# The token modulation of an expert-choice mixture on one engine instead of two

### Which function is being tuned?

```python
def modulate(x, shift, scale):
    return x * (1 + scale) + shift

vx = modulate(rms_norm(new_hx, norm2_g), sh2x, sc2x)
...
vals, idx = lax.top_k(jnp.swapaxes(probs, 1, 2), cap)      # cap = 128, 16 experts
xg = u[bidx, idx]                                          # (16, 128, 1024)
hid = silu(einsum('becd,edf->becf', xg, w_e_gate)) * einsum('becd,edf->becf', xg, w_e_up)
y = einsum('becf,efd->becd', hid, w_e_down) * vals[..., None]
return zeros_like(u).at[bidx, idx].add(y)
```

### What was edited?

ScalarE modulates all eight feature blocks, and VectorE none. VectorE makes the tail of the tokens, `x_tail`, behind the last down-weight tail (d3) instead of ahead of it. The semaphore step for VectorE's modulation, and the waits for it, are gone.

```diff
-        v_x = Steps(ctx, nc, "e_v_x", ["mod", "tail"])
+        v_x = Steps(ctx, nc, "e_v_x", ["tail"])
...
                 if known(x + 1, 1, NE):
                     wait(pe, act_x, x + 1, "mod")
-                    wait(pe, v_x, x + 1, "mod")
                 turn(ps_t, hid).then_inc(pe_ht.sem, 1)
...
                 wait(act, v_x, x - 1, "tail")
-                for k in range(KT // 2):
+                for k in range(KT):
                     last = act.activation(xm[:, k, :], ps_t[:, k, :], ACT.Identity, scale=scale2[:, k:k + 1], bias=shift2[:, k:k + 1])
                 last.then_inc(act_x.sem, 1)
                 act.wait_ge(act_x.sem, act_x.after(x, "mod"))
-                act.wait_ge(v_x.sem, v_x.after(x, "mod"))
                 act.activation(x_head[:], xm[:], ACT.Copy).then_inc(act_x.sem, 1)
...
             def tokens(x):
-                v.wait_ge(pe_xt.sem, pe_xt.after(x, "xt"))
-                v.wait_ge(act_x.sem, act_x.after(x - 1, "head"))
-                wait(v, v_x, x - 1, "tail")
-                for k in range(KT // 2, KT):
-                    last = v.tensor_scalar(xm[:, k, :], ps_t[:, k, :], scale2[:, k:k + 1], shift2[:, k:k + 1], ALU.mult, ALU.add)
-                last.then_inc(v_x.sem, 1)
                 v.wait_ge(act_x.sem, act_x.after(x, "head"))
                 v.tensor_tensor(x_tail[:], xm[:], x_head[:].bitcast(F32), ALU.subtract).then_inc(v_x.sem, 1)
...
                     if name == "d2":
                         if gu:
                             gated(e)
-                        if known(e + 1, 1, NE):
-                            tokens(e + 1)
+                if known(e + 1, 1, NE):
+                    tokens(e + 1)
```

### What did one profiled run look like?

How to read it: one execution, slowest core, us unless ns; L and a number is a source line. 1 busy time by engine, 2 the same in 40 slices (tenths; PEclk the granted TensorE clock), 3 DMA queues, 4 the chain that set the end, 5 groups by cost and what they waited for, 6 DMA issues and landing times. The chain is left out here.

```text
span 2042.1 us, 28034 instructions
## 1 busy us (share of the span) xinstructions
PE 1801.0 (88%) x10467; PEld 1492.2 (73%) x10467; DVE 1306.7 (64%) x1416; ACT 755.7 (37%) x915; POOL 653.9 (32%) x389
## 2 busy tenths in 40 slices
PE   4979999999999999999977997971899999999992
PEld 3758777878787878878765875851788788787871
DVE  3770025474646556474626885386799999999984
ACT  3201102132222323132322003533577777777762
POOL 2333343152442424151524430005024243332423
PEclk8989989999999999999998998985899999999996
DMA  7312221010110101010108763324899999999995
GB/s 258 131 65 94 94 65 42 17 46 15 46 43 19 51 26 41 21 46 15 63 37 273 243 225 136 124 85 173 310 363 386 382 388 379 389 374 393 379 324 196
DMA packets 172988, 344.98 MB, mean 169 GB/s; under 512 B 9127, under 2 KB 99980, under 8 KB 172814
## 3 DMA queue, kind: packets, MB, share of 16 engines
q1 hardware_dynamic: 160692, 304.38, 40.9%
q0 software_dynamic: 4608, 16.78, 3.2%
q10 hardware_dynamic: 7642, 23.20, 3.1%
HBM read 308.68 MB, written 35.65 MB: 169 GB/s over the span
## 5 line engine op out<-in xcount | busy, mean ns | idle before, releaser
L2069 DVE TENSOR_TENSOR e_w_tail<-e_w_raw,e_w_head 128x2048 fp32r<-128x2048 f32 x122 | 272.5, 2286 | 8.7 <-ACT e_w_head L1982 8.7
L1982 ACT ACTIVATE e_w_head<-e_w_raw 128x2048 fp32r<-128x2048 f32 x128 | 236.3, 1903 | 16.0 <-DMA e_w_raw<-in_w_e_gate 8.6
L86 PE MATMUL h_ps_z<-ux_head,h_w_head 128*128 128x512 f32 (+1 forms) x560 | 209.6, 374 | 0.0
L88 PE MATMUL h_ps_z<-ux_head,h_w_tail 128*128 128x512 f32 (+1 forms) x560 | 204.8, 366 | 0.0
L87 PE MATMUL h_ps_z<-ux_tail,h_w_head 128*128 128x512 f32 (+1 forms) x560 | 204.8, 366 | 0.0
L1891 POOL TENSOR_TENSOR e_settled<-e_zero_u 128x1 uint32<-128x1 uint32 x16 | 122.6, 7665 | 234.1 <-DVE e_rows L2108 234.1
L86 PE MATMUL h_ps_z<-ux_head,first_head 128*128 128x512 f32 (+1 forms) x352 | 136.6, 388 | 19.4 <-POOL h_w_tail L751 14.5
L2074 DVE TENSOR_TENSOR e_w_tail<-e_w_raw,e_w_head 128x2048 fp32r<-128x2048 f32 x64 | 143.7, 2290 | 8.1 <-ACT e_w_head L1988 8.1
L749 POOL TENSOR_TENSOR h_w_head<-h_w_raw,h_zeros 128x512 fp32r<-128x512 f32 x54 | 58.5, 1083 | 257.4 <-PE h_ps_z L88 254.0
L88 PE MATMUL h_ps_z<-ux_head,first_tail 128*128 128x512 f32 (+1 forms) x352 | 132.5, 376 | 0.0
L87 PE MATMUL h_ps_z<-ux_tail,first_head 128*128 128x512 f32 (+1 forms) x352 | 132.4, 376 | 0.0
(11 more groups left out here) (295 smaller groups left out, 4378.5 us busy)
## 6 DMA issues: line engine op xcount, KB each, us to landing
e_w_raw<-in_w_e_gate SPq DMA_DIRECT2D x64, 1024.0 KB, 9.5
e_w_raw<-in_w_e_up SPq DMA_DIRECT2D x64, 1024.0 KB, 7.1
e_w_raw<-in_w_e_down SPq DMA_DIRECT2D x64, 1024.0 KB, 6.8
m_w_mod<-in_w_mod SPq DMA_DIRECT2D x16, 1024.0 KB, 5.6
h_w_raw<-in_w_in SPq DMA_DIRECT2D x54, 256.0 KB, 2.9
first_raw<-in_w_in SPq DMA_DIRECT2D x36, 256.0 KB, 2.8
wmod<-in_w_mod SPq DMA_DIRECT2D x8, 1024.0 KB, 9.7
m_gate<-scr_gates SPq DMA_DIRECT2D x16, 512.0 KB, 4.5
```

The lines of the kernel that those rows point to most:

```text
L86: pe.matmul(out, w[0], x[0], start=start, stop=False)
L88: return pe.matmul(out, w[1], x[0], start=False, stop=stop)
L1982: act.activation(w_head[:, n % SPLIT], w_raw[:, n % RAW], ACT.Copy).then_inc(act_gu.sem, 1)
L2069: v.tensor_tensor(w_tail[:, n % SPLIT], w_raw[:, n % RAW], w_head[:, n % SPLIT].bitcast(F32), ALU.subtract).then_inc(v_gu.sem, 1)
```

### How long did it take before?

| | |
|---|---|
| time, median of 3 runs | 2046.54 us (2046.49 to 2047.37) |
| profiled execution, its own time | 2043.88 us |
| its span | 2042.1 us |
| PE (TensorE matmul) busy over the span | 1801.0 us, 88% |
| DVE (VectorE) busy | 1306.7 us, 64% |
| ACT (ScalarE) busy | 755.7 us, 37% |
| one 35 us stretch of the expert stage (1650 to 1685 us) | PE 34.25, DVE 33.23, ACT 25.75 us busy, granted clock 1.00, DMA share 1.02 |
| modulation on ACT, one block | 457 ns (median of 64) |
| modulation on DVE, one block | 409 ns (median of 64) |

### Did it help?

The edit hardly moved the run time (+0.19%).

The changed kernel takes 2048.82 us (median of 12 runs, 2046.52 to 2051.49), against 2046.14 us for the kernel before on the same chips (12 runs). The ratio is 1.0019, with a 95% interval of 1.0011 to 1.0028: slower by about 3.9 us (2.3 to 5.7). The medians alone lie 2.7 us apart and the means 4.0 us, so the sign is surer than the size. The ratio is still inside the band of 0.2% that counted as "same", but its interval lies wholly above 1: a small loss but a real one.

The account below looks back on a forecast made before the run. The prediction took TensorE to bound the expert stage. Steady iterations -1.3 us, expert 0 +1.4 us and expert 1 -0.6 us summed to -0.5 us: 2046.0 us, no change, range 2042.5 to 2050.5.

Parts of the forecast that it names:

- its way to a slower kernel: Steady iterations: tail of g3 pays the whole shift, each loses about 0.45 us, some 2053.5 us in all; slower 0.15.
- The tokens of expert 1 gain 0.6 us: Start of the expert stage: the tokens of expert 1 were to gain 0.6 us, a term of the sum.
- Expert 2 was counted among the steady ones, at -0.1 us: Expert 2: taken as one of 14 steady iterations, each leaving TensorE 0.1 us ahead, -1.3 us together.
- Expert 0, +1.4 us: Start: expert 0's tokens are modulated with TensorE waiting; four extra blocks on ScalarE cost 1.4 us once.
- The faster chain in a steady iteration: Steady iteration: token head and head of d3 come 0.6 us earlier; TensorE's gap shrinks from 0.75 to about 0.15 us.
- The price of the moved token tail: Steady iteration: VectorE's g0, g1, g2 move +0.55 us; a new TensorE gap of about 0.5 us opens at g3.
- What bounded the kernel before: Expert stage: TensorE bounds it, its only steady gap 0.75 us ahead of d3, traced to ScalarE's wait for VectorE's modulation.
- the 0.7 us of slack on TensorE at g3: Steady iteration before: the tail of g3 was done at 1677.32, and TensorE took it at 1678.02, 0.7 us of slack.
- The forecast of the changed kernel's loop: Steady iteration after: TensorE leaves the new gap at g3 only 0.1 us ahead of the old times.
- The prediction's sum: Whole kernel: -1.3 us steady, +1.4 us at the start, -0.6 us for expert 1, together -0.5 us.

### Why was the prediction wrong?

It forecast no change, 2046.0 us, with 2042.5 to 2050.5 as its range. The time, 2048.82 us, lies in the range, but the kernel became slower by 0.19% (0.11% to 0.28%), an interval wholly above zero. Nor did the loss come where the prediction had put its way to a slower kernel, in every steady iteration. **The main cause is the start of the expert stage: experts 0, 1 and 2 take 3.59 us more, and the steady loop, which was to pay for them, wins 0.39 us in all.** With the change applied to experts 3 to 15 alone the kernel took 2044.90 us, a ratio of 0.9999 (0.9990 to 1.0008). With it applied to experts 0 to 2 alone it took 2052.57 us, a ratio of 1.0034 (1.0021 to 1.0048); some of those 7 us are a longer spell at the low clock and a hand-over between the two orders that the changed kernel doesn't have.

In the points below, g0 to g3 are the four pieces of an expert's gate weights, and d3 is the last piece of the down weights, which comes just ahead of them. The head and the tail are the two parts into which ScalarE and VectorE split each piece, and the tokens too. An iteration is the time from the modulation of one expert's tokens to that of the next.

- **"The tokens of expert 1 gain 0.6 us": the step that failed.** They lose 0.82 us. The step took ScalarE's wait of 2.08 us for VectorE from a steady iteration and used it for all experts. But that wait was VectorE's backlog, and at the start there is none. Before, for expert 1, VectorE's half began 0.26 us after ScalarE's, and ScalarE waited 0.21 us for it. Taking all eight blocks moves the token head from 1.71 to 2.93 us after the start of the modulation, 1.22 us later. TensorE was waiting for what follows the token head, the head and then the tail of g0: its first gate product of expert 1 comes 1.22 us later too. Some 0.4 us of that came back through the clock. After the wait TensorE ran at the low one of its two levels, 1.2 GHz, for 5.2 us, where it had been 6.0 us before. Expert 1 in the kernel before (its modulation starts at 1448.02 us) and in the changed kernel (1451.70 us):

```profile
1448.28 1.36 DVE L2092 TENSOR_SCALAR e_xm<-e_ps_turn,scale,shift 128x128 f32<-128x128 f32 x4
1449.73 1.06 ACT L2004 ACTIVATE e_x_head<-e_xm 128x1024 fp32r<-128x1024 f32 x1 [0.21 <-DVE e_xm L2092]
1455.06 0.77 PE L86 MATMUL e_ps_gate<-e_w_head,e_x_head 128*128 128x512 f32 x1 [4.21 <-DVE e_w_tail L2069]
```

```profile
1454.63 1.06 ACT L2002 ACTIVATE e_x_head<-e_xm 128x1024 fp32r<-128x1024 f32 x1
1459.96 0.77 PE L86 MATMUL e_ps_gate<-e_w_head,e_x_head 128*128 128x512 f32 x1 [3.48 <-DVE e_w_tail L2067]
```

- **Expert 2 was counted among the steady ones, at -0.1 us.** It lost 0.94 us. ScalarE had waited 1.00 us for VectorE there, and four more modulations cost more than that, so VectorE came to d3 0.42 us later (5.83 us after the start of the modulation instead of 5.41); then the moved tail came on top. Changing one thing at a time splits the loss: this iteration takes 34.52 us before, 34.90 with the modulation alone moved, 35.06 with the token tail alone moved, 35.46 with both. Two rows of the kernel before (modulation from 1480.85 us) and one of the changed kernel (from 1485.35 us):

```profile
1483.35 1.06 ACT L2004 ACTIVATE e_x_head<-e_xm 128x1024 fp32r<-128x1024 f32 x1 [1.00 <-DVE e_xm L2092]
1486.26 2.29 DVE L2074 TENSOR_TENSOR e_w_tail<-e_w_raw,e_w_head 128x2048 fp32r<-128x2048 f32 x1 [0.58 <-ACT e_w_head L1988]
```

```profile
1491.18 2.29 DVE L2072 TENSOR_TENSOR e_w_tail<-e_w_raw,e_w_head 128x2048 fp32r<-128x2048 f32 x1 [4.69 <-ACT e_w_head L1987]
```

- **Expert 0, +1.4 us: the mechanism was right, the size somewhat low.** The gate products start 1.46 us later after the start of the modulation (5.37 us instead of 3.91). Another 0.37 us went to the clock: TensorE restarted at 1426.63 us at 1.2 GHz and came to 2.4 GHz near 1431.1, after 4.5 us, where it had taken 3.7. One stretch of the kernel before, with the rise in it, and three of the changed kernel (the clock stands third from the end, where 0.50 is 1.2 GHz; a value between is a stretch with the change of level in it):

```profile
core 0: us, PE busy (x) PEld busy (x) DVE busy (x) ACT busy (x) POOL busy (x), PEclk, DMA share, GB/s
1426.00:1428.00 2.00, 2.00 (x8) 1.57 (x7) 0.00 (x0) 0.00 (x0) 0.00 (x0) 0.75 0.00 0
```

```profile
1428.00:1430.00 2.00, 2.00 (x6) 1.54 (x5) 0.00 (x0) 0.00 (x0) 0.00 (x0) 0.50 0.00 0
1430.00:1432.00 2.00, 2.00 (x7) 1.54 (x7) 0.00 (x0) 0.19 (x1) 0.00 (x0) 0.73 0.00 0
1432.00:1434.00 2.00, 2.00 (x10) 1.65 (x9) 0.17 (x1) 1.98 (x2) 0.00 (x0) 1.00 0.00 0
```

- **The faster chain in a steady iteration: right.** The head of d3 was to come 0.6 us earlier, and it came 0.67 us earlier after the turned tokens (3.89 us instead of 4.56). Eight modulations took 2.90 us. The Trainium skill ("VectorE: DVE Perf Modes", the section on the TRN2 errata) gives 172 cycles plus the elements at 1.2 GHz for a ScalarE operation from PSUM, which makes, as an estimate, 250 ns for one block and 2.0 us for eight. The trace does not agree: a block takes 457 ns, and the pace is 350 ns.
- **The price of the moved token tail, a new gap at g3 that takes back nearly all of the gain: right in kind, somewhat low in size.** The prediction left a gain of 0.09 us an iteration, and 0.04 was measured, 35.46 us against 35.50; over the iterations from expert 3 on that is 0.39 us instead of 1.1. What the chain had won went into the move of the token tail: with all of the modulation on ScalarE but the tail left ahead of d3, an iteration took 34.84 us and the kernel 2041.70 us, a ratio of 0.9980 (0.9971 to 0.9989). The move gives back 0.62 us in each iteration, about 7.4 us over twelve.
- **What bounded the kernel before: wrong.** The prediction named TensorE, and followed TensorE's wait ahead of d3 back to VectorE's half of the modulation, but no further. That half begins with no idle time, and VectorE then waits only 1.19 and 0.58 us in the whole iteration, both times for work of ScalarE that its own half had released. So VectorE, not TensorE, closed that loop. The half in the kernel before, in the iteration in which ScalarE's own half starts at 1657.27 us:

```profile
1659.39 1.37 DVE L2092 TENSOR_SCALAR e_xm<-e_ps_turn,scale,shift 128x128 f32<-128x128 f32 x4
```

With half of the modulation kept on VectorE and the token tail alone moved, an iteration took 36.62 us, longer by 1.12 us, the whole pace of that tail, and the 0.7 us of slack on TensorE at g3 saved nothing. The forecast of the changed kernel's loop survived this, since taking the modulation from VectorE does tie the loop to TensorE. The Trainium skill ("Trainium Architecture — The Big Picture", the section on what this means for kernel authors) says that the engines are independent, so that one holds up another only through a semaphore. The trace agrees: ScalarE and VectorE both needed only the turned tokens, yet started their halves 2.12 us apart (1657.27 and 1659.39 us in the kernel before).

The prediction's sum was -0.5 us, while the trace has +3.2 us from expert 0 to expert 15, and 3.9 us (2.3 to 5.7) were timed. Of the 3.7 us between sum and trace, expert 1 makes up 1.42 us, expert 2 1.03 us, the iterations from expert 3 on 0.7 us and expert 0 0.43 us; what is left lies behind expert 15's mark.

### What carries over to other kernels?

A wait read in a steady iteration is a property of the backlog there. Before its removal is credited to the first passes of a software pipeline, look at the same wait in those passes: here it was 0.21, 1.00 and then 2.08 us. When an engine is relieved, check that work which used to hide in its wait still does: the token tail was free between the token head and the next weight head, and cost 0.62 us an iteration behind it. And of a gap on the busiest engine, follow the chain back until it closes on itself: an instruction that starts with no idle time was held by nothing but its own engine's program, so the chain goes on through that program and not to another engine.

### What was not expected of the hardware?

After a wait, the time at the low clock was not the same from run to run. In the last expert, after 5.98 us of waiting in both, TensorE came back to 2.4 GHz some 3.5 us after its restart in the kernel before and some 6 us after it in the changed kernel, and the same 48 products took 12.40 and 13.58 us from first to last start. The granted clock had not fallen at the same point of that wait either: 3.3 us ahead of the restart in the kernel before, 0.8 us ahead of it in the changed kernel. The other kernels had the same wait there, of 5.97 or 5.98 us. With the change in experts 3 to 15 alone the clock fell 3.3 us ahead of the restart and came back 3.5 us after it; with the modulation alone moved it was 2.7 and 4.2 us, with the token tail alone moved 1.8 and 5.1 us, and with the change in experts 0 to 2 alone 1.4 and 5.4 us. So where it fell late it came back late. A difference of about 1 us between two single profiles can be that alone. What sets it was not tried. It is also open why the steady iteration is 35.50 us with the change in the loop alone and 35.46 us with the change everywhere.
